# Feed-forward with 512-column moving operands, and routing merged over token tiles

### What does this kernel compute?

```python
def hier_moe(h, ...):        # the first block, once
    # softmax over 4 group logits, the best group, the best 2 of its 8 experts,
    # gate = p(group) * softmax over the two expert logits; sum of gate * expert(h)
    ...

def swiglu(h, w1, w3, w2):   # D = 1024, F = 2816
    return (jax.nn.silu(h @ w1) * (h @ w3)) @ w2

for l in range(DEPTH_2):     # two layers
    x = x + 0.5 * swiglu(rmsnorm_2(x, ffn1_norm[l]), ffn1_w1[l], ffn1_w3[l], ffn1_w2[l])
    ...
    x = x + 0.5 * swiglu(rmsnorm_2(x, ffn2_norm[l]), ffn2_w1[l], ffn2_w3[l], ffn2_w2[l])
```

### What was edited?

The high and low part of `normed_T` become two halves of one tensor. In the way up, the high weights move both parts of the tokens in one matmul of 512 columns into the two halves of a bank, and the low weights move the high part into the first half (256 columns). Each hidden block now fills two banks, and VectorE sums the halves with a reduce before it scales. In the routing, high and low of the router's weights are one moving operand of 72 columns, both token tiles go into one bank, and each step of the choice handles both tiles. The low part of the gathered tokens moves from GpSimd to VectorE, and the unrounded `work` is made later, as only the extra blocks read it.

```diff
+            def wide_features(n, bank, src, key=None):
+                chunk = chunks[n % CHUNKS]
+                w = Split(*(x.rearrange("p (t n) -> p t n", t=DT) for x in (chunk.hi, chunk.lo)))
+                halves = tiles(bank)
+                def high(k):
+                    return e.matmul(halves, w.hi[:, k, :], src.both[:, k, :, :], start=(k == 0), stop=(k == DT - 1),
+                                    skip_group_check=True)
+                def low(k):
+                    return e.matmul(halves[:, 0, :], w.lo[:, k, :], src.hi[:, k, :], start=False, stop=False,
+                                    skip_group_check=True)
+                e.wait_ge(*W("chunk_lo", n))
+                for k in range(DT):
+                    if key and k % 2 == 0:
+                        e.wait_ge(*W("normed_lo", key, k // 2))
+                    last = [step(k) for step in ((high, low) if k == 0 else (low, high))][-1]
+                last.then_inc(*M("chunk_used", n))
...
                 for f in range(n_f):
-                    bank = loose[f % 4]
-                    if f > 3:
-                        e.wait_ge(*W("up_scaled", r, f - 4))
+                    if f > 1:
+                        e.wait_ge(*W("up_added", r, f - 2))
                     for j in range(2):
-                        features(up_chunk(n0, f, j), bank[:, j * T:(j + 1) * T], normed, r if f == j == 0 else None)
+                        wide_features(up_chunk(n0, f, j), loose[f % 2 * 2 + j], normed, r if f == j == 0 else None)
...
                     up = scaled_up[f % 2][:, 0:2 * T]
                     e.wait_ge(*W("chunk_used", up_chunk(n0, f, 1)))
-                    e.tensor_tensor(tiles(up), tiles(loose[f % 4][:, :]), on_pair(row), ALU.mult).then_inc(
-                        *M("up_scaled", r, f))
+                    parts = loose_banks[:, f % 2 * 1024:(f % 2 + 1) * 1024].rearrange("p (j s t) -> p j t s", s=2, t=T)
+                    e.tensor_reduce(tiles(up), parts, AX.X, ALU.add).then_inc(*M("up_added", r, f))
+                    e.wait_ge(*W("up_added", r, f))
+                    e.tensor_tensor(tiles(up), tiles(up), on_pair(row), ALU.mult).then_inc(*M("up_scaled", r, f))
...
                 for t in range(TT):
+                    hi_and_lo = loose[0][:, 2 * t * N_LOGITS:2 * (t + 1) * N_LOGITS]
                     for k in range(DT):
-                        last = three(loose[t][:, 0:N_LOGITS], normed[:, k, t * P:(t + 1) * P], w_router[:, k, :],
-                                     k == 0, k == DT - 1)
-                    last.then_inc(*M("routing_tensor", "logits", t))
+                        x = normed[:, k, t * P:(t + 1) * P]
+                        e.matmul(hi_and_lo.rearrange("p (h n) -> p h n", h=2), x.hi, small_both[:, k, :, 0:N_LOGITS],
+                                 start=(k == 0), stop=False, skip_group_check=True)
+                        last = e.matmul(hi_and_lo[:, 0:N_LOGITS], x.lo, w_router.hi[:, k, :], start=False,
+                                        stop=(k == DT - 1), skip_group_check=True)
+                last.then_inc(*M("routing_tensor", "logits"))
                 rank = loose[2]
-                e.wait_ge(*W("routing_vector", "routed"))
+                e.wait_ge(*W("routing_vector", "chosen"))
...
             def route_tokens():
-                for t in range(TT):
-                    r = route[:, t * 128:(t + 1) * 128]
...
+                r, pk = by_tile(route), by_tile(picks[:, :])
...
+                for t in range(TT):
+                    e.wait_ge(*W("work_hi", t))
+                    e.scalar_tensor_tensor(by_rows(work_split.lo[:, t, :]), by_columns(resid[:, t, :]),
+                                           rms_of("router")[:, t:t + 1], by_rows(work_split.hi[:, t, :].bitcast(F32)),
+                                           ALU.mult, ALU.subtract).then_inc(*M("work_lo", t))
+                e.wait_ge(*W("routing_tensor", "logits"))
+                settled(e.tensor_reduce(logits, loose[0][:, 0:4 * N_LOGITS].rearrange("p (t h n) -> p t n h", t=TT, h=2),
+                                        AX.X, ALU.add))
...
+                settled(e.tensor_tensor(group8, pick1, pick2, ALU.add))
+                for t in range(TT):
+                    last = e.tensor_tensor(by_group(chosen[:, :, :], t), to_groups(group8, t), in_group(t), ALU.mult)
+                last.then_inc(*M("routing_vector", "chosen"))
+                e.wait_ge(*W("routing_scalar", "second_exp"))
...
-                settled(e.tensor_scalar(more, count, float(SLOTS), None, ALU.is_gt))
-                for k in range(2, T // SLOTS):
-                    settled(e.tensor_scalar(tmp, count, float(k * SLOTS), None, ALU.is_gt))
-                    last = e.tensor_tensor(more, more, tmp, ALU.add)
...
+                over = by_expert[:, 4:4 + T // SLOTS - 1]
+                settled(e.tensor_scalar(over, index[0:N_EXPERTS, 1:T // SLOTS], float(SLOTS), count, ALU.mult, ALU.is_lt))
+                e.tensor_reduce(more, over, AX.X, ALU.add).then_inc(*M("routing_vector", "more_blocks"))
...
-            def work_rest():
-                for t in range(TT):
-                    e.wait_ge(*W("work_hi", t))
-                    e.tensor_tensor(by_rows(work_split.lo[:, t, :]), by_columns(work[:, t, :]),
-                                    by_rows(work_split.hi[:, t, :].bitcast(F32)), ALU.subtract).then_inc(
-                                        *M("work_lo", t))
```

More of the change, by code:

```diff
@@ L165, with __init__ @@
 class Split:
-    def __init__(self, hi, lo):
+    def __init__(self, hi, lo, both=None):
         self.hi = hi
         self.lo = lo
+        self.both = both
     def __getitem__(self, at):
@@ L331, in split, with beside @@
                            for part in ("hi", "lo")))
+        def beside(name):
+            x = ctx.enter_context(nc.sbuf_tensor(name, [P, 2, DT, T], F32R))
+            return Split(x[:, 0, :, :], x[:, 1, :, :], x[:, :, :, :].rearrange("p s k t -> p k s t"))
         const_at = a["constants_at"]
@@ L346, in build @@
                           for j, part in enumerate(("hi", "lo"))))[:, :] for i in range(CHUNKS)]
-        normed = split("normed_T", P, DT, T)
+        normed = beside("normed_T")
         mix_T = split("mix_T", P, DT, T)
@@ L359, in build @@
         back_split = [ctx.enter_context(nc.sbuf_tensor(f"back_{i}", [P, T], F32R))[:, :] for i in range(2)]
-        small_split = split("w_small", P, DT, N_LOGITS + LOWRANK)
+        small_both = ctx.enter_context(nc.sbuf_tensor("w_small", [P, DT, 2, N_LOGITS + LOWRANK], F32R))
+        small_split = Split(small_both[:, :, 0, :], small_both[:, :, 1, :])
         w_router, w_lowrank = small_split[:, :, 0:N_LOGITS], small_split[:, :, N_LOGITS:]
@@ L375, in build @@
         picks = ctx.enter_context(nc.sbuf_tensor("picks", [P, 16], U32))
-        banks = [ctx.enter_context(nc.psum_tensor(f"bank_{i}", [P, 512], F32)) for i in range(8)]
-        y_banks, loose = banks[0:4], banks[4:8]
+        y_banks = [ctx.enter_context(nc.psum_tensor(f"bank_{i}", [P, 512], F32)) for i in range(4)]
+        loose_banks = ctx.enter_context(nc.psum_tensor("loose_banks", [P, 4 * 512], F32))
+        loose = [loose_banks[:, 512 * i:512 * (i + 1)] for i in range(4)]
         mem_tok, mem_T = work, normed
@@ L906, in extra_blocks @@
                         e.wait_ge(*W("extra_gpsimd", "extra_hot", b))
+                        e.wait_ge(*W("work", 1))
                         if b:
@@ L1184, in mixer @@
                 e.wait_ge(*W("small_loaded"))
-                e.activation(small_split.hi[:, :, :], w_small[:, :, :], ACT.Copy).then_inc(*M("small_hi"))
+                e.activation(small_split.hi, w_small[:, :, :], ACT.Copy).then_inc(*M("small_hi"))
                 for t in range(TT):
@@ L1274, in router @@
                 for t in range(TT):
+                    e.activation(by_rows(work_split.hi[:, t, :]), by_columns(resid[:, t, :]), ACT.Copy,
+                                 scale=rms_of("router")[:, t:t + 1]).then_inc(*M("work_hi", t))
+                r = by_tile(route)
+                group8, one = r[:, :, 36:44], r[:, :, 112:128]
+                e.wait_ge(*W("routing_vector", "group_max"))
+                for t in range(TT):
+                    last = e.activation((lb[:, 28:32], stats[:, 56:60])[t], group8[:, t, 0:N_GROUPS], ACT.Exp,
+                                        bias=one[:, t, 8:9], accum_out=one[:, t, 9:10])
+                last.then_inc(*M("routing_scalar", "group_exp"))
+                e.wait_ge(*W("routing_vector", "top_difference"))
+                e.activation(one[:, :, 12:13], one[:, :, 11:12], ACT.Exp).then_inc(*M("routing_scalar", "second_exp"))
+                for t in range(TT):
                     e.activation(work[:, t, :], resid[:, t, :], ACT.Copy, scale=rms_of("router")[:, t:t + 1]).then_inc(
                         *M("work", t))
-                    e.wait_ge(*W("work", t))
```

(86 more changed lines are left out.)

### What does the profiler show before the change?

One profiled execution on the slowest core, in us unless ns is written; L12 is line 12 of the kernel. 1 busy time (PEld: TensorE's weight loads), 2 busy tenths in 40 slices (PEclk: granted clock), 3 DMA queues, 4 the chain that ended last, 5 costly groups with the idle time before them and its releaser, 6 DMA issues.

```text
span 1979.8 us, 26369 instructions
## 1 busy us (share of the span) xinstructions
PE 1805.2 (91%) x10982; PEld 1431.6 (72%) x10982; DVE 979.5 (49%) x1398; ACT 766.5 (39%) x1122; POOL 43.6 (2%) x34
## 2 busy tenths in 40 slices
PE   7978699989898869999889999999999898989997
PEld 6846344334333369999778789998998778879996
DVE  5654311101111066566965466666656785446564
ACT  6444101001010054446345454445444644545443
POOL 0001000000000000000200000000000020000000
PEclk9977699999999989999999999999999899999999
DMA  9414199999999965554345345555555424525540
GB/s 336 138 43 149 79 421 421 421 422 421 421 421 421 410 227 192 191 186 161 107 139 180 107 150 180 184 190 170 192 191 171 151 89 155 183 88 171 183 159 32
DMA packets 194986, 428.32 MB, mean 216 GB/s; under 512 B 9888, under 2 KB 136112, under 8 KB 170288
## 3 DMA queue, kind: packets, MB, share of 16 engines
q1 hardware_dynamic: 192976, 422.92, 58.2%
q10 hardware_dynamic: 1888, 3.67, 0.5%
HBM read 425.51 MB, written 1.05 MB: 215 GB/s over the span
## 4 chain that ended last, share of the span: by engine, by line
PE 72%; DMA 14%; DVE 8%; ACT 3%; issue 2%; SPq 1%; DVEq 0%; ACTq 0%
PE bank L528 19%; PE bank L529 18%; PE bank L530 18%; DMA arena<-in_expert_w 13%; PE bank L832 6%; PE bank L869 2%; DVE chunk_lo L1503 2%; PE bank L602 1%; PE bank L573 1%; PE bank L809 1%; ACT chunk_hi L1112 1%; PE bank L811 1%; PE bank L1061 1%; PE bank L628 1%; PE bank L881 1%
## 5 line engine op out<-in xcount | busy, mean ns | idle before, releaser
L1503 DVE TENSOR_TENSOR chunk_lo<-arena,chunk_hi 128x1024 fp32r<-128x1024 f32 x416 | 510.6, 1253 | 267.7 <-ACT chunk_hi L1112 267.7
L528 PE MATMUL bank<-normed_T_hi,chunk_hi 128*128 128x256 f32 x1824 | 516.4, 283 | 12.7 <-DVE normed_T_lo L1534 7.3
L1112 ACT ACTIVATE chunk_hi<-arena 128x1024 fp32r<-128x1024 f32 x416 | 425.3, 1050 | 245.3 <-PE bank L530 243.3
L529 PE MATMUL bank<-normed_T_lo,chunk_hi 128*128 128x256 f32 x1824 | 512.9, 281 | 0.0
L530 PE MATMUL bank<-normed_T_hi,chunk_lo 128*128 128x256 f32 x1824 | 512.7, 281 | 0.0
L528 PEld LDWEIGHTS bank<-normed_T_hi,chunk_hi 128*128 128x128 f32 x1824 | 344.0, 189 | 19.0 <-issue 8.9
L529 PEld LDWEIGHTS bank<-normed_T_lo,chunk_hi 128*128 128x128 f32 x1824 | 344.4, 189 | 3.7
L530 PEld LDWEIGHTS bank<-normed_T_hi,chunk_lo 128*128 128x128 f32 x1824 | 344.3, 189 | 0.0
L528 PE MATMUL bank<-chunk_hi,mix_T_hi 128*128 128x512 f32 x512 | 205.5, 401 | 2.0 <-issue 1.1
L529 PE MATMUL bank<-chunk_lo,mix_T_hi 128*128 128x512 f32 x512 | 203.6, 398 | 0.0
L530 PE MATMUL bank<-chunk_hi,mix_T_lo 128*128 128x512 f32 x512 | 203.0, 397 | 0.0
(11 more groups left out here) (312 smaller groups left out, 1930.1 us busy)
## 6 DMA issues: line engine op xcount, KB each, us to landing
arena<-in_expert_w SPq DMA_DIRECT2D x192, 1024.0 KB, 24.1
arena<-in_ffn_w SPq DMA_DIRECT2D x132, 1024.0 KB, 5.2
arena<-in_w_in SPq DMA_DIRECT2D x32, 1024.0 KB, 7.5
arena<-in_xa_wkv SPq DMA_DIRECT2D x16, 1024.0 KB, 5.4
arena<-in_w_out SPq DMA_DIRECT2D x12, 1024.0 KB, 5.2
arena<-in_xa_wq SPq DMA_DIRECT2D x8, 1024.0 KB, 5.1
arena<-in_xa_wo SPq DMA_DIRECT2D x8, 1024.0 KB, 4.9
k_T<-in_mem ACTq DMA_DIRECT2D x2, 1024.0 KB, 4.8
```

Of the source, the lines that this page charges most:

```text
L528: e.matmul(out_ap, lhs.hi, rhs.hi, start=first, stop=False)
L529: e.matmul(out_ap, lhs.hi, rhs.lo, start=False, stop=False)
L1112: e.activation(chunk_part(c, chunks[c % CHUNKS].hi), chunk_source(c), ACT.Copy).then_inc(*M("chunk_hi", c))
L1503: e.tensor_tensor(lo, chunk_source(c), hi.bitcast(F32), ALU.subtract).then_inc(*M("chunk_lo", c))
```

### How long did it take before?

| | us |
|---|---|
| median of 3 runs (1981.71 to 1983.73) | 1982.99 |
| the profiled execution, its own time | 1981.57 |
| its span | 1979.8 |
| PE busy | 1805.2 (91%) |
| DVE busy | 979.5 (49%) |
| ACT busy | 766.5 (39%) |
| POOL busy | 43.6 (2%) |
| 1824 matmuls of L528 with normed_T, 256 columns, mean | 0.283 |
| 512 matmuls of L528 with chunk_hi moving, 512 columns, mean | 0.401 |
| DVE L1943, the scaling out of PSUM, 128x512, median of 88 | 0.692 |
| DVE L1503, chunk_lo, 128x1024 in SBUF, median in a feed-forward | 1.225 |
| experts, 250 to 700 us of the span | DMA 419 GB/s, share 1.02 |
| 200 to 215 us of the span | DMA 0 GB/s, PEclk 0.50 |

### What did the forecast say?

TensorE was taken to bound the kernel where the feed-forward change acts, with routing a serial chain. Minus 6.4 (wide matmuls), plus 10 (feed-forward ends), minus 9.7 (routing) gave minus 6 us: 1977 us, between 1968 and 1987 us.

### Faster or slower?

New time over old: 0.9972, so close to no change.

The kernel with the change takes 1979.21 us (median of 20 runs), the kernel before 1983.87 us beside it. The ratio is 0.9972, with a 95% interval of 0.9965 to 0.9979: about 5.6 us less (0.28%), between 4.2 and 6.9 us; the two medians alone differ by 4.7 us. The profiled execution has a span of 1973.9 us, 5.9 us less than before.

A forecast was written before the change was run, and what follows sets the result against it.

The forecast's parts named there:

- Time follows columns, so the wide matmul brings little: Feed-forward way up: a 512 and a 256 take 351.0 ns, not 355.6 ns, in 1408 places: minus 6.4 us.
- The longer VectorE chain shows at both ends of each feed-forward, 8 times 1.25 us: First and last way down: TensorE already waits for VectorE, so the added reduce shows fully: plus 10 us.
- In mid-stage VectorE has room: Mid-stage hidden blocks: VectorE's waits of 1.4 us and 0.46 us per block take in the 1.25 us more.
- The strongest way to be slower that I named: Feed-forward: 512-column matmul brings nothing, VectorE falls behind 0.1 to 0.2 us in 88 blocks: about 1990 us; chance slower 0.13.
- The feed-forwards cost 3.6 us net: All feed-forwards: minus 6.4 us from wide matmuls against plus 10 us from the longer chain at both ends.
- Routing gives 9.7 us: Routing's serial chain: merged, counting starts at 199.2 us instead of 208.41 us, and 0.5 us goes behind it: minus 9.7 us.
- The 0.5 us forecast behind the counting: Routing, after the counting starts: a further 0.5 us goes, part of the minus 9.7 us.
- What routing saves reaches the end, as the experts are DMA-bound and their first weights wait: Routing to experts: with weights already loaded, the saving starts the DMA-bound experts earlier; minus 9.7 us.
- Two tiny copies were held up beside GpSimd's subtraction: Routing chain: two tiny copies took 1.83 and 2.67 us beside GpSimd's subtraction, against 0.17 us for tile 1's.

### Why was the prediction right, and which of its terms were off?

The main cause of the measured outcome: the routing is a serial stretch, with TensorE nearly idle and the experts' weights already loaded, and the change shortens it. With the changed routing alone and the old feed-forward the kernel took 1971.54 us beside 1984.19 us, ratio 0.9937. The new feed-forward gives back about half of that: alone it took 1989.85 us beside the same 1984.19 us, ratio 1.0030. Together they measured 0.9972, and the prediction had 1977 us, 6 us less, against 1979.21 us measured and about 5.6 us less by the ratio. The direction and the sum held; the two large terms were each off by 2 to 3 us, in opposite directions (the new feed-forward cost 6 us where 3.6 us were forecast, the routing gave 12.5 us where 9.7 us were forecast). That the forecast difference lies within 1 us of the measured one is luck.

- **"Time follows columns, so the wide matmul brings little": held.** A 512-column and a 256-column matmul were forecast at 351.0 ns per k; the trace after has 351.9 ns, where three of 256 columns took 355.6 ns. A hidden block takes 8.43 us in place of 8.48 us. The forecast of minus 6.4 us over 88 blocks was too high by 2 us: 0.05 us times 88 is 4.4 us. TensorE issued 1424 fewer matmuls for 6 us less of busy time.
- **"The longer VectorE chain shows at both ends of each feed-forward, 8 times 1.25 us": held.** The reduce took 1.22 us and the multiply behind it 0.69 us, in place of one scaling of 0.69 us. TensorE's waits before the first and the last way down grew from 0.44 and 0.24 us to 1.84 and 1.50 us. The trace names VectorE as the cause only for the last way down. But with only the first and the last hidden block of each feed-forward put back to the narrow form the waits were 0.59 and 0.24 us, and the kernel took 1970.45 us, where the full change takes 1979.21 us.
- **"In mid-stage VectorE has room": held.** VectorE went from 90.97 to 114.37 us busy in a window of 150 us, and TensorE was busy for 149.73 and then 150.00 us. The strongest way to be slower that I named, VectorE falling behind in each block, did not come about.
- **"The feed-forwards cost 3.6 us net": too low.** The new feed-forward alone, with the routing of before, cost 6 us. Three of the four cost 1.5 us each in the traces, and the first one 3.1 us. What is more in the first is a clock effect: its first ways up ran at a granted clock of 0.50 (1.2 GHz) from 702.6 to 706.6 us, where before the clock was back at 2.4 GHz by 713.2 us and the ways up began at 714.6 us. It is not the wide form's: with the changed routing and the old feed-forward the start of the stage took 15.65 us too, and with the new feed-forward and the old routing 14.12 us, against 15.76 us with both and 14.19 us with neither. Against the kernel with the changed routing alone, whose clock fell alike, the four cost 6.2 us, and most of what the forecast lacked is the 2 us by which the gain of the wide matmuls was set too high.
- **"Routing gives 9.7 us": too low.** With the changed routing alone the kernel took 12.5 us less. From the first matmul of the logits to the gather it was 37.1 us and is 25.8 us, 11.3 us less. The start of the chain was forecast 7.5 us after the first matmul of the logits and came 7.7 us after it. But I had taken the merged chain as 30 steps of 0.2 us, 6.4 us in all, and it took 4.58 us (193.26 to 197.84 us): steps of the two tiles that don't need each other, such as the two maxima, stand only 0.09 us apart. The sum spoke of merging alone; part of what it saves is that the gates are now computed behind the start of the counting. The 0.5 us forecast behind the counting were 0.45 us. Another 1.0 us came behind it: the clock was back at 2.4 GHz earlier in the gather, which took 9.68 us in place of 10.65 us.
- **"What routing saves reaches the end, as the experts are DMA-bound and their first weights wait": held.** From the experts' first way up to the first feed-forward both kernels take 477.2 and 477.3 us, and that first way up starts 12.0 us earlier.
- **"Two tiny copies were held up beside GpSimd's subtraction": the mechanism held, its price did not.** Before, a copy of 4 and a cast of 8 elements took 1.83 and 2.67 us for tile 0. The same two instructions for tile 1, and GpSimd's timeline, both in the kernel before:

```profile
202.04 0.17 DVE L1774 COPY scratch<-scratch 128x4 f32<-128x4 f32 x1
...
202.72 0.17 DVE L1777 CAST scratch<-picks 128x8 f32<-128x8 uint32 x1
```

```profile
190.05 2.86 POOL L2130 TENSOR_TENSOR mix_T_lo<-k_T,mix_T_hi 128x1024 fp32r<-128x1024 f32 x1 [88.84 <-ACT mix_T_hi L1278]
193.25 2.85 POOL L2130 TENSOR_TENSOR mix_T_lo<-k_T,mix_T_hi 128x1024 fp32r<-128x1024 f32 x1 [0.34 <-ACT mix_T_hi L1278]
```

  The copy ran from 191.10 to 192.93 us and the cast from 193.45 to 196.12 us: both end 0.02 us after GpSimd's, at 192.91 and 196.10 us. With the subtraction cut to one column, both took 0.17 us. The Trainium skill, SBUF — State Buffer, section "Who interferes with whom", says that VectorE's copy and cast can use a pair of ports that they share with GpSimd, and that whichever begins first holds it for its whole instruction while the other is blocked. The trace agrees. But of these 4.16 us only 2.18 us reached the counting, since ScalarE's exponential came next in line and was late itself; with ScalarE's rounding also out of the way it was 4.12 us. The other 6.69 us of the 10.81 us up to the counting are a balance: the chain for both tiles, without any contention, took 13.61 us one tile after the other and takes 4.58 us with the change, but starts 2.34 us later. Of these 9.03 us I estimate, from the rows of the steps that serve the gates alone (2.1 us a tile), that 4.2 us come from putting these steps behind the start of the counting and 4.8 us from merging the tiles; no run separates the two.

What stays open: how the gain up to the counting divides between merging and order, and how the half clock falls in each execution. Only the traces show where it falls; of the timed runs its mean is on record, and of the 20 runs with the change the fastest (1975.14 us) has a mean of 0.971 and the slowest (1981.42 us) 0.962. The 1.7 us that the unchanged stages took less lie within what these stages differ by from one profiled execution to another (490 to 495 us).

### What carries over to other kernels?

Joining matmuls to the 512-column limit gains little by itself when distances already go by columns: compare the distance per column of both widths in the trace first, here 0.463 and 0.454 ns. If the joined form puts the summing on another engine, look at the first and the last block of each stage, where nothing covers the longer chain; keep the short form there and the long one between (here the traces gave 0.9 us a stage against the short form throughout). A serial stretch of small instructions is shortened by letting each serve all tiles, and by putting behind it what the engine that waits does not read; look at which tile that engine waits for. A wait taken out of it is worth only what the next wait in line leaves.

### What did the runs show of the hardware that I had not expected?

- VectorE's copy of 4 elements per partition took 1.83 us and its cast of 8 took 2.67 us while a GpSimd subtraction of 1024 elements per partition ran. The scaling out of PSUM just ahead of that copy ran beside the same subtraction and took 0.26 us, as it did for tile 1 with GpSimd idle. With a one-column subtraction the copies took 0.17 us.
- ScalarE rounding 1024 elements into permuted order took 2.12 us and a straight copy of as many 1.15 us; VectorE took 2.08 us per tile for the permuted low part, where its straight pass over 1024 elements takes 1.23 us.
- At half clock a matmul of 72 columns followed the one before at the same distance as one of 36: 16 pairs took 6.8 us and 24 of 36 columns 5.1 us, 0.21 us each.
